# Dense products of a two-model block: three rounded matmuls over split operands replaced by plain fp32 matmuls in halves of 64 columns

## The chip, the core and the metric

The kernel runs on one core of one Trainium2 chip. The core has a matrix engine (TensorE, written PE in the profile, with its weight loads as PEld), VectorE (DVE), ScalarE (ACT), GpSimd (POOL) and SyncE (SP, which here only starts transfers). Operands lie in SBUF with 128 partitions, results of TensorE in PSUM. The metric is the device time of one execution in microseconds (us); a measurement is the median of several executions.

## What is computed

Two small transformer-like models run one after the other on a sequence of 512 tokens with 1024 channels, all in fp32:

```
first_block, layer 0: h = modulate(rmsnorm(x));  proj = h @ mix_w_in;  pool mixer + chunk attention;  x += gate * (mix @ mix_w_out)
             layer 1: h = modulate(rmsnorm(x));  zxbcdt = h @ ssm_w_in;  mamba2 scan, 8 groups;       x += gate * (g @ ssm_w_out)
             each layer then: hier_moe, 32 experts of width 128, the best 2 per token;                x += gate * ffn
final rmsnorm
second_block, layer 0: z = rms_norm(x) @ ev_w_in;  gmlp mixer + causal attention;                     x += [..] @ ev_w_out
              layer 1: s5_mixer(rms_norm(x));  g_a, g_b = split(gelu(y) @ od_w_glu);                  x += g_a * sigmoid(g_b)
              each layer then: conv_ffn (2816 wide);  x += sigmoid(rms_norm(x) @ ple_w_gate) * (p @ ple_w_proj)
```

Most of the arithmetic is in the products with weights: mix_w_in, mix_w_out, ssm_w_in, ssm_w_out, ev_w_in, ev_w_out, ffn_w_up, ffn_w_down, ple_w_gate, ple_w_proj, od_w_glu and the experts' w1, w3 and w2.

## The kernel before

Channels lie on the partitions and tokens along the row: X and the input of a product are [128, 8, 512] tiles. A *unit* is 1 MB of weights, a tile [128, 2048] that SP loads with two transfers (`load_unit`, from line 674). A unit holds 8 tiles of input channels by 256 output channels. TensorE turns it into one *pair* of PSUM banks (512 tokens each) by 16 products of 128 input channels, 128 output channels and 512 tokens (`unit_channels`, `first_unit`, `last_unit`); in `unit_tokens` (the last two units of mixin, four of evin) the weights are the moving operand, and a unit is 32 products with 256 columns each. There are 146 units outside the experts.

A product must have nearly fp32 precision, and it is made of three matmuls in fp32r, a format that TensorE takes in fewer passes but that keeps fewer bits of an operand. Each operand is split into a rounded high part and the rest: weights into WH and WL, inputs into HH and HL (FHH and FHL in the ffn, PH and PL in ple, GH and GL for the experts' rows). `mm3` (lines 527 to 531) adds high times high, high times low and low times high in PSUM.

The splitting is work of its own. For the units POOL does it (`split_unit`, lines 824 to 837: one TENSOR_SCALAR of 2048 columns, four TENSOR_TENSOR of 512). For the inputs ACT writes the high part and DVE or POOL the low one (`pool_norm` line 1126, `dve_cut` line 1051, `low` line 2814, `rest` line 1410). For the experts ACT and DVE split the weights (`act_expert_high`, `weights`) and the gathered rows (`rows`). RAW, WH and WL are rings of two units: SP may load unit u when unit u-2 is split, POOL may split it when unit u-2 is used up.

TensorE's stages in order: columns, norm and `ada` (the modulation from `c`), mixin (8 units), attention 0, mixout (4), router 0, experts 0, norm, ssm (24 units in 8 groups) and ssmout (8), router 1, experts 1, norm, evin (10), attention 1, evout (4), ffn 0 (22 units up, 12 down), ple 0 (6), s5 (8 steps), glu (8), ffn 1, ple 1, store. The experts' stage has 39 slots per layer. A slot is, on TensorE, in this order: the transposes of the next slot's 128 gathered rows (L1812), the transpose of the previous slot's hidden tile (L1832), the product with w1 and w3 (8 products of 256 columns, `mm3`), and the product of the previous slot with w2 (L1842: two matmuls of 512 columns in plain fp32, not split).

Three places use plain fp32 matmuls that matter below. L2275 (ssm scores) has a full weight tile of 128 columns and 512, 384, 256 and 128 moving columns. L1368 (attention output) has one head, so 64 weight columns, with the same four widths. L2288 (ssm heads) has two heads of 64 weight columns which go to the two halves of the PSUM partitions, again with the four widths, and its loop is written so that the two halves alternate:

```python
        for i in range(NT):
            for hd in (2 * m, 2 * m + 1):
                a = (hd % 2) * HD
                ins = nc.tensor.matmul(bank[a:a + HD, i * P:SEQ], XDT[:, i, hd * HD:hd * HD + HD], ...)
```

A plain fp32 matmul call appears as two records in the trace (both with the call's line), an fp32r one as one.

Of the kernel before, what the change touches and what calls it, by code (L numbers as in the profile page):

```python
# [20 lines left out]
P = 128  # L21
SEQ = 512
D = 1024
# [16 lines left out]
NO_ROW = 8192.0  # L40

# [100 lines left out]
class Engine:  # L142
# [29 lines left out]
    def loop(self, times, per):  # L172
        return Loop(self, times, per)


class Loop:


    def __init__(self, engine, times, per):
        self.engine, self.times, self.per = engine, times, per  # L180

    def __enter__(self):
        self.fori = self.engine.e.Fori(0, self.times)
        i = self.fori.__enter__()
        self.saved = {}
        for sem, n in self.per.items():
            entry = self.engine._entry(sem)
            self.saved[sem.name] = (entry[0], entry[1])
            entry[1] = i * n + (entry[1] + entry[0])
            entry[0] = 0  # L190
        return i

    def __exit__(self, *exc):
        if exc[0] is None:
            for sem, n in self.per.items():
                entry = self.engine._entry(sem)
                assert entry[0] == n, (sem.name, entry[0], n)
                done, before = self.saved[sem.name]
                entry[0], entry[1] = done + self.times * n, before
        return self.fori.__exit__(*exc)  # L200


# [31 lines left out]
def build(nc, t, out):  # L234
# [11 lines left out]
    HH = sb("HH", [P, KD, SEQ], F32R)  # L246

    r = ExitStack()
    HL = sb("HL", [P, KD, SEQ], F32R, r)
    r.close()  # L250
    HF = sb("HF", [P, KD, SEQ])
    RAW = sb("RAW", [P, 2, UNIT])
    WH = sb("WH", [P, 2, UNIT], F32R)
    WL = sb("WL", [P, 2, UNIT], F32R)
# [39 lines left out]
    TURN = sb("TURN", [P, 2])  # L294
# [38 lines left out]
    W2RAW = sb("W2RAW", [P, 2, D], F32, r)  # L333
    XG = sb("XG", [P, 2, D], F32, r)
    OG = sb("OG", [P, 2, D], F32, r)
    GH = sb("GH", [P, 2, KD, P], F32R, r)
    GL = sb("GL", [P, 2, KD, P], F32R, r)
# [3 lines left out]
    IDENT_R = sb("IDENT_R", [P, P], F32R, r)  # L341
    STRICT = sb("STRICT", [P, P], F32, r)
    ROUTER_WH = sb("ROUTER_WH", [P, KD, GROUPS + EXPERTS], F32R, r)
    ROUTER_WL = sb("ROUTER_WL", [P, KD, GROUPS + EXPERTS], F32R, r)
# [26 lines left out]
    r2 = region()  # L371
    DT_WH = sb("DT_WH", [P, KD, SSM_H], F32R, r2)
    DT_WL = sb("DT_WL", [P, KD, SSM_H], F32R, r2)
    r2.close()
# [22 lines left out]
    FG_WH = sb("FG_WH", [P, KD, HEADS], F32R, r)  # L397
    FG_WL = sb("FG_WL", [P, KD, HEADS], F32R, r)
# [9 lines left out]
    FHH = sb("FHH", [P, FB, SEQ], F32R, r)  # L408
    FHL = sb("FHL", [P, FB, SEQ], F32R, r)
# [3 lines left out]
    PH = sb("PH", [P, 2, SEQ], F32R, r)  # L413
    PL = sb("PL", [P, 2, SEQ], F32R, r)
# [51 lines left out]
    SHIFT_ROW = GL[:, 0].rearrange("p k n -> p (k n)").bitcast(F32)  # L466
# [20 lines left out]
    landed = [sem("unit_landed0"), sem("unit_landed1")]  # L487
    split_hi = sem("split_hi")
    split_ready = sem("split_ready")
# [14 lines left out]
    pre_ready, hi_ready, h_ready = sem("pre_ready"), sem("hi_ready"), sem("h_ready")  # L504
    norm_pre, norm_hi = sem("norm_pre"), sem("norm_hi")
    part_ready, part_used, total_ready = sem("part_ready"), sem("part_used"), sem("total_ready")
    h_released, cut_hi = sem("h_released"), sem("cut_hi")
# [25 lines left out]
    def unit_channels(pe, u, pair, xh, xl, tiles, first=True, last=True, off=0):  # L533

        s = u % 2
        pe.e.wait_ge(split_ready, off + (u + 1))
# [7 lines left out]
    def first_unit(pe, u, pair, h, off=0):  # L544

        s = u % 2
        pe.e.wait_ge(split_ready, off + (u + 1))
        for k in range(KD):
            pe.e.wait_ge(h_ready, h + k + 1)
            for m in range(2):  # L550
                c = (k * 2 + m) * P
                ins = mm3(pair[:, m, :], WH[:, s, c:c + P], WL[:, s, c:c + P], HH[:, k, :], HL[:, k, :], k == 0, k == KD - 1)
        ins.then_inc(unit_done, 1)

    def last_unit(pe, u, pair):

        s = u % 2
        pe.e.wait_ge(split_ready, u + 1)
        for k in range(KD):
            for m in range(2):  # L560
                c = (k * 2 + m) * P
                ins = mm3(pair[:, m, :], WH[:, s, c:c + P], WL[:, s, c:c + P], HH[:, k, :], HL[:, k, :], k == 0, k == KD - 1)
            if k < KD - 1:
                ins.then_inc(h_released, 1)
        ins.then_inc(unit_done, 1)

    def unit_tokens(pe, u, pair):

        s = u % 2
        pe.e.wait_ge(split_ready, u + 1)  # L570
        for tt in range(NT):
            o = pair[:, tt // 2, (tt % 2) * 256:(tt % 2) * 256 + 256]
            for k in range(KD):
                c, a = slice(k * 256, k * 256 + 256), slice(tt * P, tt * P + P)
                ins = mm3(o, HH[:, k, a], HL[:, k, a], WH[:, s, c], WL[:, s, c], k == 0, k == KD - 1)
        ins.then_inc(unit_done, 1)

    def full_pair(eng, u, p, off=0):

        eng.e.wait_ge(unit_done, off + (u + 1))  # L580
        return PAIR[p % 2]

    hh = lambda k: HH[:, k, :]
    hl = lambda k: HL[:, k, :]
# [83 lines left out]
    moe_units = {plan.u[f"moe{layer}"] + s for layer in range(2) for s in range(SLOTS)}  # L668

    def landed_count(u):  # L670

        return sum(16 if v in moe_units else 32 for v in range(u % 2, u + 1, 2))

    def load_unit(sp, first, second, off=0, u=None):

        if u is None:
            u = sp_unit[0]
            sp_unit[0] += 1
        s = u % 2
        if u >= 2 or not isinstance(off, int):  # L680
            sp.wait_ge(split_ready, off + (u - 1))
        for src, dst in (first, second):
            sp.dma_start(dst(RAW[:, s, :]), src).then_inc(landed[s], 16)

    def block_unit(w, c0, rows=KD, row0=0):
# [3 lines left out]
        part = lambda a, b: (view[:, row0 + a:row0 + b, bass.ds(c0, 256)] if not isinstance(c0, int)  # L689
                             else view[:, row0 + a:row0 + b, c0:c0 + 256],  # L690
# [3 lines left out]
    def paired_unit(w1, c1, w2, c2):  # L694

        def part(w, c, m):
            cols = slice(c, c + P) if isinstance(c, int) else bass.ds(c, P)
            return (w.rearrange("(k p) n -> p k n", p=P)[:, :, cols],
# [7 lines left out]
    def sp_load_all(engine):  # L706
# [18 lines left out]
        def ffn(layer):  # L725
            u0 = plan.u[f"ffn{layer}"]
            w = t["ffn_w_up_2"][layer]
            with sp.Fori(0, FB // 2) as i:
                for b in range(2):
                    load_unit(sp, *paired_unit(w, i * 256 + b * P, w, i * 256 + (b * P + FF)), off=i * 2, u=u0 + b)  # L730
            w = t["ffn_w_down_2"][layer]
            with sp.Fori(0, 2) as i:
                for c in range(2):
                    for j, (k0, n) in enumerate(((0, 8), (8, 8), (16, 6))):
# [3082 lines left out]
```

## Time and profile before

| | us |
|---|---|
| median of 3 runs | 2764.61 (2763.96 to 2767.06) |
| the profiled execution | 2766.05 |
| its span, from the first to the last instruction | 2764.1 |

The profile is one execution. Its page gives the busy time of each engine, the span in 40 slices with the granted clock of TensorE (PEclk, tenths of full speed; over the whole span the mean was 0.938), and groups of instructions by source line. Records of matmuls overlap, since they are pipelined and their ends are modelled; the time that a matmul costs is therefore read here from the start of one record to the start of the next. Waits name the instruction that ended an engine's idle time.

### The profile page before, as it was taken

The numbers are of one execution on the slowest core, as the hardware profiler recorded it, in microseconds if no ns is written. First come the engines' busy times: TensorE is split into PE (matmuls) and PEld (weight loads), VectorE is DVE, ScalarE is ACT, GpSimd is POOL, SyncE is SP. The second block draws the span as 40 slices with busy tenths as digits, with TensorE's granted clock in tenths as the row PEclk, the third lists the DMA queues.
The fourth block names the chain that finished last, engine by engine and source line by source line (L and its number), as shares of the span: only waits on it lengthen the run. The fifth ranks groups of instructions, "written<-read, shape, count | busy, mean of one in ns | idle before, by whom it ended". The sixth has DMA issues, their size and how long they took to land.

```text
span 2764.1 us, 36708 instructions
## 1 busy us (share of the span) xinstructions
PE 2495.0 (90%) x12718; PEld 1986.0 (72%) x12718; DVE 1801.5 (65%) x2200; ACT 964.4 (35%) x1494; POOL 1469.9 (53%) x1234
## 2 busy tenths in 40 slices
PE   4978989978999998999497789999996889999998
PEld 3754777856777776878386558888885778888887
DVE  6769866757787875667687857665137945666324
ACT  2013257742444432777312323222014631222102
POOL 4730334426555552344365126676779937666675
PEclk8977989989999998999798789999998999999999
DMA  8735569953333323899432113332241023333222
GB/s 312 261 131 205 190 241 331 325 176 92 99 99 93 98 83 116 282 337 311 141 81 80 65 54 92 105 93 89 98 125 47 32 67 94 91 103 95 95 88 84
DMA packets 319122, 386.73 MB, mean 140 GB/s; under 512 B 51578, under 2 KB 259214, under 8 KB 318902
## 3 DMA queue, kind: packets, MB, share of 16 engines
q1 hardware_dynamic: 261424, 335.84, 37.1%
q10 hardware_dynamic: 34438, 28.08, 3.3%
q0 software_dynamic: 23168, 21.59, 2.4%
q8 instruction: 57, 0.93, 0.1%
q14 instruction: 35, 0.29, 0.0%
HBM read 397.62 MB, written 55.41 MB: 164 GB/s over the span
## 4 chain that ended last, share of the span: by engine, by line
PE 35%; POOL 20%; issue 18%; DVE 14%; DMA 9%; ACT 2%; SPq 0%; ACTq 0%; POOLq 0%; DVEq 0%
POOL WL L837 14%; PE PAIR L529 6%; PE PAIR L530 5%; PE PAIR L531 5%; POOL WH L833 5%; PE PAIR L1842 4%; PE BANK L529 2%; PE BANK L530 2%; PE BANK L531 2%; DMA RAW<-in_ffn_w_up 2%; DMA RAW<-in_moe_w 2%; PE PAIR L1812 2%; DVE ADA_SUM L634 1%; PE BANK L2288 1%; DVE ADA_SUM L632 1%
## 5 line engine op out<-in xcount | busy, mean ns | idle before, releaser
L837 POOL TENSOR_TENSOR WL<-RAW,WH 128x512 fp32r<-128x512 f32 x584 | 815.1, 1426 | 12.2
L529 PE MATMUL PAIR<-HH,WH 128*128 128x512 f32 x1792 | 712.5, 398 | 56.1 <-POOL HL L1126 29.9
L530 PE MATMUL PAIR<-HL,WH 128*128 128x512 f32 x1792 | 702.6, 392 | 0.0
L531 PE MATMUL PAIR<-HH,WL 128*128 128x512 f32 x1792 | 702.1, 392 | 0.0
L832 POOL TENSOR_TENSOR TURN<-ONES 128x1 f32<-128x1 f32 x146 | 33.6, 230 | 890.0 <-PE PAIR L531 811.5
L529 PEld LDWEIGHTS PAIR<-HH,WH 128*128 128x128 f32 x1792 | 339.7, 190 | 140.9 <-issue 44.2
L530 PEld LDWEIGHTS PAIR<-HL,WH 128*128 128x128 f32 x1792 | 340.0, 190 | 71.4 <-issue 2.4
L531 PEld LDWEIGHTS PAIR<-HH,WL 128*128 128x128 f32 x1792 | 339.5, 189 | 71.8
L833 POOL TENSOR_SCALAR WH<-RAW 128x2048 fp32r<-128x2048 f32 x146 | 284.9, 1951 | 0.0
L2022 POOL DMA_INDIRECT XG<-htok_scratch,GATHER_I x78 | 107.1, 1373 | 257.3 <-PE PAIR L1812 151.3
L529 PE MATMUL BANK<-WH,GH 128*128 128x256 f32 x624 | 181.1, 290 | 0.0
L530 PE MATMUL BANK<-WL,GH 128*128 128x256 f32 x624 | 174.1, 279 | 0.0
L531 PE MATMUL BANK<-WH,GL 128*128 128x256 f32 x624 | 173.8, 279 | 0.0
L1842 PE MATMUL PAIR<-W2RAW,HT 128*128 128x512 f32 x312 | 148.0, 596 | 6.4 <-ACT HT L1884 4.7
L529 PE MATMUL PAIR<-FHH,WH 128*128 128x512 f32 x352 | 138.7, 394 | 0.0
L531 PE MATMUL PAIR<-FHH,WL 128*128 128x512 f32 x352 | 138.0, 392 | 0.0
L530 PE MATMUL PAIR<-FHL,WH 128*128 128x512 f32 x352 | 136.6, 388 | 0.0
L1949 DVE TENSOR_TENSOR WL<-RAW,WH 128x1024 fp32r<-128x1024 f32 x78 | 95.6, 1226 | 54.8 <-ACT WH L1760 54.7
L1943 DVE TENSOR_TENSOR GL<-PAIR,GH 128x1024 fp32r<-128x1024 f32 x78 | 95.5, 1224 | 50.6 <-ACT GH L1878 50.6
L2832 DVE TENSOR_TENSOR X<-PAIR,X 128x1024 f32<-128x1024 f32 x8 | 9.8, 1225 | 179.3 <-PE PAIR L531 179.3
L1812 PEld LDWEIGHTS PAIR<-IDENT,XG 128*128 128x128 f32 x624 | 83.4, 192 | 59.4 <-issue 34.3
L2794 DVE TENSOR_TENSOR PAIR<-PAIR,RSTD 128x1024 f32<-128x1024 f32 x44 | 54.2, 1232 | 109.8 <-PE PAIR L531 109.7
(530 smaller groups left out, 4841.7 us busy)
## 6 DMA issues: line engine op xcount, KB each, us to landing
RAW<-in_moe_w SPq DMA_DIRECT2D x156, 512.0 KB, 7.0
RAW<-in_ffn_w_up SPq DMA_DIRECT2D x88, 512.0 KB
W2RAW<-in_moe_w SPq DMA_DIRECT2D x78, 512.0 KB, 6.1
ADA_B<-in_ada_w SPq DMA_DIRECT2D x30, 1024.0 KB, 5.3
RAW<-in_ssm_w_in SPq DMA_DIRECT2D x48, 512.0 KB
ADA_A<-in_ada_w SPq DMA_DIRECT2D x18, 1024.0 KB, 7.7
RAW<-in_ffn_w_down SPq DMA_DIRECT2D x32, 512.0 KB
RAW<-in_ev_w_in SPq DMA_DIRECT2D x20, 512.0 KB
```

Source lines behind the costliest of these rows:

```text
L529: nc.tensor.matmul(o, wh, xh, start=start, stop=False)
L530: nc.tensor.matmul(o, wh, xl, start=False, stop=False)
L531: return nc.tensor.matmul(o, wl, xh, start=False, stop=stop)
L832: pool.tensor_tensor(TURN[:, s:s + 1], ONES[:, 0:1], ONES[:, 0:1], ALU.mult)
L833: pool.tensor_scalar(WH[:, s], RAW[:, s], 1.0, 1.0, ALU.mult, ALU.mult).then_inc(split_hi, 1)
L837: ins = pool.tensor_tensor(WL[:, s, c], RAW[:, s, c], WH[:, s, c].bitcast(F32), ALU.subtract)
L1812: ins = nc.tensor.transpose(pair[:, k // 4, (k % 4) * P:(k % 4) * P + P], rows_of(s)[:, :, k], IDENT[:])
L1842: ins = nc.tensor.matmul(pair[:, m, :], HT[:, s % 2, :], W2RAW[:, s % 2, c], start=True, stop=True)
L1943: dve.e.tensor_tensor(GL[:, s % 2].rearrange("p (b k) n -> p b (k n)", b=2), PAIR[p % 2][:], GH[:, s % 2].rearrange("p (b k) n -> p b (k n ...
L1949: dve.e.tensor_tensor(WL[:, u % 2, 0:D], RAW[:, u % 2, 0:D], WH[:, u % 2, 0:D].bitcast(F32), ALU.subtract).then_inc(w["w1_low"], 1)
L2022: pool.e.indirect_dma_start(XG[:, s % 2, :], None, htok_dram, bass.IndirectOffsetOnAxis(ap=GATHER_I[:, s:s + 1], axis=0), bounds_check=SEQ ...
L2794: dve.e.tensor_tensor(pair[:], pair[:], bcast(RSTD[:], 1, 2), ALU.mult).then_inc(w["scaled"], 1)
```

## The change

Every product with weights becomes plain fp32. `mm3` goes, and `product` takes its place: two matmul calls, one for output columns 0 to 63 and one for 64 to 127, with the same moving operand. Nothing is split any more: WH, WL, HH, HL, GH, GL, FHH, FHL, PH and PL go, and with them POOL's `split_units` and `pool_norm`, `act_expert_high`, `dve_cut` and the rest. One tile H (FH, GT, PROWS) remains. The freed room holds a ring of six units (RING) and four w2 buffers (W2_RING). SP waits for `unit_done` of six units before. Where a product's input can be read where it lies, no copy is made: G in ssmout, X in ple. In the modulated norms DVE writes X times RSTD and ACT applies gain and shift. The small products for the router, dt and the forget gate become single plain matmuls, and the router's transposes one instead of two. All loops over registers are written out. Three waits are new: SP before the s5 table BB, POOL before the strip, ACT before the copy of V0. Two pieces of `ada` in mixin move behind the token units, and the pool windows on DVE move into `dve_ada_mixin`.

```diff
-    def mm3(o, wh, wl, xh, xl, start, stop):
-
-        nc.tensor.matmul(o, wh, xh, start=start, stop=False)
-        nc.tensor.matmul(o, wh, xl, start=False, stop=False)
-        return nc.tensor.matmul(o, wl, xh, start=False, stop=stop)
+    def unit_landed(eng, u):
+
+        eng.wait_ge(landed[u % RING], 32 * (u // RING + 1))
+
+    def product(o, w, x, start, stop):
+
+        for a in (0, HD):
+            ins = nc.tensor.matmul(o[a:a + HD], w[:, a:a + HD], x, start=start, stop=stop)
+        return ins
+
+    def unit_channels(pe, u, pair, x, tiles, first=True, last=True):
+
+        unit_landed(pe.e, u)
         for m in range(2):
             for k in range(tiles):
                 c = (k * 2 + m) * P
-                ins = mm3(pair[:, m, :], WH[:, s, c:c + P], WL[:, s, c:c + P], xh(k), xl(k),
-                          first and k == 0, last and k == tiles - 1)
+                ins = product(pair[:, m, :], RAW[:, u % RING, c:c + P], x(k), first and k == 0, last and k == tiles - 1)
         ins.then_inc(unit_done, 1)
...
+        if u >= RING:
+            sp.wait_ge(unit_done, u + 1 - RING)
         for src, dst in (first, second):
-            sp.dma_start(dst(RAW[:, s, :]), src).then_inc(landed[s], 16)
+            sp.dma_start(dst(RAW[:, u % RING, :]), src).then_inc(landed[u % RING], 16)
...
-        pool.tensor_tensor(TURN[:, s:s + 1], ONES[:, 0:1], ONES[:, 0:1], ALU.mult)
-        pool.tensor_scalar(WH[:, s], RAW[:, s], 1.0, 1.0, ALU.mult, ALU.mult).then_inc(split_hi, 1)
-        pool.wait_ge(split_hi, off + (u + 1))
-        for part in range(4):
-            c = slice(part * 512, part * 512 + 512)
-            ins = pool.tensor_tensor(WL[:, s, c], RAW[:, s, c], WH[:, s, c].bitcast(F32), ALU.subtract)
-        ins.then_inc(split_ready, 1)
...
+            act.e.activation(H[:, k, :], HF[:, k, :], ACT.Identity, bias=mod(*norm_shift[n], k), scale=norm_gain[n](k)).then_inc(h_ready, 1)
-
-    def pool_norm(pool):
-
-        for k in range(KD):
-            pool.wait(norm_hi)
-            pool.e.tensor_tensor(HL[:, k, :], norm_buffer(k), HH[:, k, :].bitcast(F32), ALU.subtract).then_inc(h_ready, 1)
...
+            pe.e.wait_ge(evac[p % 2], p // 2 + 1)
+            unit_landed(pe.e, u)
+            both = RAW[:, u % RING].rearrange("p (m k n) -> p k m n", m=2, k=KD)
             for k in range(KD):
-                wh, wl = (a[:, u % 2].rearrange("p (m k n) -> p k m n", m=2, k=KD)[:, k] for a in (WH, WL))
-                ins = mm3(bank[:, 0:256].rearrange("p (m n) -> p m n", m=2), GH[:, s % 2, k, :], GL[:, s % 2, k, :], wh, wl,
-                          k == 0, k == KD - 1)
+                ins = product(bank[:, 0:256].rearrange("p (m n) -> p m n", m=2), GT[:, s % 2, k, :], both[:, k], k == 0, k == KD - 1)
             ins.then_inc(unit_done, 1)
...
             for m in range(2):
-                c = slice(m * SEQ, m * SEQ + SEQ)
-                ins = nc.tensor.matmul(pair[:, m, :], HT[:, s % 2, :], W2RAW[:, s % 2, c], start=True, stop=True)
+                ins = product(pair[:, m, :], HT[:, s % 2, :], W2RAW[:, s % W2_RING, m * SEQ:m * SEQ + SEQ], True, True)
             ins.then_inc(w["down"], 1)
...
-            dve.wait(w["rows_hi"])
-            dve.e.tensor_tensor(GL[:, s % 2].rearrange("p (b k) n -> p b (k n)", b=2), PAIR[p % 2][:],
-                                GH[:, s % 2].rearrange("p (b k) n -> p b (k n)", b=2).bitcast(F32), ALU.subtract).then_inc(evac[p % 2], 1)
...
+            dve.wait(w["rows"])
+            dve.e.tensor_copy(GT[:, s % 2].rearrange("p (b k) n -> p b (k n)", b=2), PAIR[p % 2][:]).then_inc(evac[p % 2], 1)
...
         if first == 0:
+            sp.wait_ge(unit_done, plan.u["ple0"])
             sp.dma_start(BB[:].rearrange("p a t c -> p (a t c)"), bb_dram).then_inc(w["reloaded"], 16)
...
-        split_units(pool.e, 0, 2)
+        unit_landed(pool.e, 1)
         pool_strip_dram(pool.e)
-        pool_norm(pool)
-        split_units(pool.e, 2, 4)
-        split_units(pool.e, 4, 6)
+        pool.e.wait_ge(unit_done, 4)
         pool_strip(pool.e)
```

## Rows read from the trace of the kernel before

**Rows 1.** The page: span, parts 1 and 2, TensorE and its clock.
```profile
span 2764.1 us, 36708 instructions
PE 2495.0 (90%) x12718; PEld 1986.0 (72%) x12718; DVE 1801.5 (65%) x2200; ACT 964.4 (35%) x1494; POOL 1469.9 (53%) x1234
PEclk8977989989999998999798789999998999999999
```

**Rows 2.** Busy time in stretches: us, PE, PEld, DVE, ACT, POOL, clock, DMA, GB/s.
```profile
646.00:1017.00 371.00, 369.12 (x1701) 276.82 (x1699) 285.32 (x390) 157.74 (x154) 194.09 (x158) 1.00 0.31 97
...
2104.00:2246.00 142.00, 105.73 (x1089) 91.21 (x1090) 129.29 (x130) 80.59 (x186) 111.43 (x101) 0.92 0.13 38
```

**Rows 3.** Groups by line and form: products, first of the three lines of each.
```profile
L529 PE MATMUL PAIR<-HH,WH 128*128 128x512 f32 x1792 | 712.5, 398 | 56.1 <-POOL HL L1126 29.9 <-ACT Q L1213 14.8 <-issue 3.5
...
L529 PE MATMUL BANK<-WH,GH 128*128 128x256 f32 x624 | 181.1, 290 | 0.0
...
L529 PE MATMUL PAIR<-FHH,WH 128*128 128x512 f32 x352 | 138.7, 394 | 0.0
...
L529 PE MATMUL PAIR<-WH,HH 128*128 128x256 f32 x192 | 55.8, 291 | 0.0
...
L529 PE MATMUL PAIR<-PH,WH 128*128 128x512 f32 x32 | 12.9, 403 | 3.8 <-POOL WL L837 3.8
```

**Rows 4.** Timeline of TensorE inside an ssm unit: start us, duration us, record.
```profile
699.59 0.39 PE L531 MATMUL PAIR<-HH,WL 128*128 128x512 f32 x1
```

**Rows 5.** Timeline of TensorE over one expert slot of layer 0.
```profile
484.50 0.28 PE L531 MATMUL BANK<-WH,GL 128*128 128x256 f32 x1
...
486.88 0.28 PE L531 MATMUL BANK<-WH,GL 128*128 128x256 f32 x1
487.00 1.88 PE L1842 MATMUL PAIR<-W2RAW,HT 128*128 128x512 f32 x4
488.71 1.05 PE L1812 MATMUL PAIR<-IDENT,XG 128*128 128x128 f32 x8
...
492.44 1.88 PE L1842 MATMUL PAIR<-W2RAW,HT 128*128 128x512 f32 x4
```

**Rows 6.** Timeline of TensorE: plain fp32, full width, then what follows.
```profile
717.50 2.32 PE L2275 MATMUL BANK<-CONV 128*128 128x512 f32 x8
719.66 0.59 PE L2298 MATMUL BANK<-SQ,ONES 128*128 128x512 f32 x1
```

**Rows 7.** The same for one head of 64 columns alone.
```profile
237.93 2.37 PE L1368 MATMUL PAIR<-PT,V 128*64 128x512 f32 x8
240.22 0.94 PE L645 MATMUL BANK<-ONES,ADA_SUM 128*128 128x1 f32 x7
```

**Rows 8.** The same for two heads of 64 columns that alternate.
```profile
702.99 0.39 PE L531 MATMUL PAIR<-HH,WL 128*128 128x512 f32 x1
703.31 2.37 PE L2288 MATMUL BANK<-DECAY,XDT 128*64 128x512 f32 x16
705.61 0.50 PE L529 MATMUL PAIR<-HH,WH 128*128 128x512 f32 x1
```

**Rows 9.** Waits of TensorE: engine, tile, line <- releaser: us, times, longest.
```profile
PE PAIR L529 <- POOL HL L1126: 29.9, 6, 11.2
PE BANK L645 <- DVE ADA_SUM L634: 23.1, 2, 11.9
...
PE PAIR L529 <- ACT Q L1213: 14.8, 1, 14.8
...
PE PAIR L529 <- POOL WL L837: 4.1, 3, 2.7
```

**Rows 10.** Timeline of the norm ahead of ssm: first scaling, first matmul.
```profile
624.59 2.64 DVE L1160 TENSOR_TENSOR TMP<-X,RSTD 128x512 f32<-128x512 f32 x2
...
630.95 0.77 PE L529 MATMUL PAIR<-HH,WH 128*128 128x512 f32 x1 [11.24 <-POOL HL L1126]
```

**Rows 11.** Groups of DVE in the s5 stage, 2104 to 2246 us.
```profile
L3575 DVE TENSOR_TENSOR HL<-SQ,HH 128x512 f32 (+1 forms) x7 | 5.5, 783 | 2.4 <-DVE XS L3565 2.4
```

More of the change, by code:

```diff
@@ L170, in link @@
         self.wait(self.chain)
[L172 to L200, printed above, removed]
 def column_vectors(t):
@@ L666, in build, with load_unit @@
     sp_unit = [0]
[L668 to L681, printed above, removed]
+    def load_unit(sp, first, second):
+        u = sp_unit[0]
+        sp_unit[0] += 1
+        if u >= RING:
+            sp.wait_ge(unit_done, u + 1 - RING)
         for src, dst in (first, second):
-            sp.dma_start(dst(RAW[:, s, :]), src).then_inc(landed[s], 16)
+            sp.dma_start(dst(RAW[:, u % RING, :]), src).then_inc(landed[u % RING], 16)
     def block_unit(w, c0, rows=KD, row0=0):
@@ L1259, in dve_ada_mixin @@
             dve_ada(dve, 4 * q, 4 * q + 4)
+            if q == 4:
+                for g in range(4):
+                    dve_pool_window(dve, g)
         for q in range(2, 6):
@@ L1783, in slot_bank @@
         return plan.b[f"slots{layer}"] + 2 * s + turned
-    def slot_loop(eng, first, step, per, lead=1):
-        first()
-        for s in range(lead):
-            step(None, s)
-        passes = (SLOTS - 1 - lead) // 2
-        with eng.loop(passes, per) as e:
-            for s in (lead, lead + 1):
-                step(e, s)
-        for s in range(lead + 2 * passes, SLOTS + lead):
-            step(None, s)
-    def stage(e, s, behind=0):
-        return e is not None or 0 <= s - behind < SLOTS
     def pe_moe(pe, layer):
@@ L1855, in pe_moe @@
-        slot_loop(pe, lambda: rows(None, 0), step, {gathered[0]: 16, gathered[1]: 16, w2_landed[0]: 16, w2_landed[1]: 16})
+        rows(0)
+        for s in range(SLOTS + 1):
+            if s + 1 < SLOTS:
+                rows(s + 1)
+            if s:
+                turn(s - 1)
+            if s < SLOTS:
+                up(s)
+            if s:
+                down(s - 1)
         if layer == 0:
@@ L1956, in hidden @@
             dve.e.tensor_tensor(HID[:, s % 2, :], HS[:, s % 2, :], BANK[b % 4][:, P:2 * P], ALU.mult).then_inc(bank_free[b % 4], 1)
-        def first():
-            weights(None, 0)
-            weights(None, 1)
-            rows(None, 0)
-        def step(e, s):
-            if stage(e, s, -1):
-                if s or e is not None:
-                    weights(e, s + 1)
-                rows(e, s + 1)
-            if stage(e, s):
-                hidden(e, s)
-        slot_loop(dve, first, step, {w["rows_hi"]: 2, w["silu"]: 2})
+        rows(0)
+        for s in range(SLOTS):
+            if s + 1 < SLOTS:
+                rows(s + 1)
+            hidden(s)
         if layer == 0:
@@ L2668, in pe_gmlp @@
         evin_copied(pe, 8)
-    def act_gmlp(act):
-        for g in range(4):
-            act.wait(pre_ready)
-            act.e.activation(HH[:, g, :], VSQ[:, g, :], ACT.Copy).then_inc(hi_ready, 1)
     def dve_gmlp_norm(dve):
```

864 lines of the change are left out of this document (283 added, 581 removed).

## The prediction

> **What bounds the kernel now.** I read the page first: TensorE is busy for 90% of the span, POOL for 53% and DVE for 65%, and the granted clock sinks only in a few slices [rows 1]. A busy share is an average, so the stretches come next. In the ssm stage TensorE is busy for 369.12 of 371.00 us at the full clock, DVE for 285 and POOL for 194 [rows 2]. So the large product stages are set by TensorE alone. The s5 stage is another kind: there DVE is busy for 129.29 of 142 us and TensorE waits [rows 2]. The list of waits then tells what TensorE lost elsewhere; the readers should see that few of these waits belong to the splitting: 29.9 us for POOL's low part of a normalised input, in 6 places, and 4.1 us for POOL's low weights [rows 9]. The chain of waits names POOL's weight split often, but that engine runs a unit ahead and stops for the ring, and TensorE hardly waits for it [rows 9].
>
> The question is therefore what one product costs on TensorE in the two ways, counted from start to start of its records.
>
> **Before.** In an ssm unit the record at 699.59 us is followed, 15 records later, by the one at 702.99 [rows 4, 8]: 3.40 / 15 = 0.2267 us for an fp32r matmul of 512 columns, and 3 of them make 0.680 us per product. In the expert slot the one at 484.50 is followed 21 records later by 486.88 [rows 5]: 0.1133 us at 256 columns, 0.340 us per product.
>
> **After.** The trace has the new form already. With full weight tiles of 128 columns, four plain fp32 matmuls with together 1280 moving columns take 719.66 - 717.50 = 2.16 us [rows 6], which is 0.864 us for 512 columns; the w2 product takes 488.71 - 487.00 = 1.71 us for two matmuls, 0.855 us each [rows 5]. One head of 64 weight columns alone takes 2.29 us for the same 1280 columns [rows 7], so half the width is no faster. Two heads that alternate, 16 records instead of 8, take 705.61 - 703.31 = 2.30 us [rows 8]. This is the decisive row: the two halves run side by side, and together they cost what a full tile costs, no less. `product` issues its calls in just this order, half by half. Its differences, one moving operand for both halves and long streams, have no row. I take 0.860 us at 512 columns and 0.430 at 256. The bounds are 0.855 [rows 5] and 2.30 x 512 / 1280 = 0.92, which puts all of the start and end of the head block on the products [rows 8].
>
> **The sum on TensorE.**
> 1. Products of 512 columns: 1792 + 352 + 32 = 2176 [rows 3], times 0.860 - 0.680 = 0.180: +392 us. Bounds: 0.175 gives +381, 0.24 gives +522.
> 2. Products of 256 columns: 624 + 192 = 816 [rows 3], times 0.090: +73 us. The 192 of the token units I price like the experts'.
> 3. The narrow products for router, dt and forget gate grow by some 0.18 us each, and the router's second set of transposes goes. That cancels within 2 us, and both stand in stages where DVE or a transfer ends the wait: 0.
> 4. The w2 product was plain already and becomes two halves: 0.
> 5. Changes between full tiles and halves. Before the head block the distance is 703.31 - 702.99 = 0.32 instead of 0.23 us, and block against full tiles is 2.30 against 2.16 [rows 6, 8]: 0.09 + 0.14 = 0.23 us for going in and coming out. In a slot the transposes stay full width and w1, w3 and w2 become halves, one round trip, 78 times: +18 us. In ssm the heads no longer cause one and the scores now do: 0. Bounds: 0 and twice this, +36.
>
> Together +483 us. On the fifth term, the row shows a distance that grows by 0.09 us at one edge. The Trainium skill, TensorEngine Tiling (Array Packing), Key Properties, says that changing the tiling mode drains TensorE, which speaks against this change in the experts' stage. A full drain seen as the tail that a record has beyond its distance, some 0.16 us at each of 156 edges, would be an estimate of 25 us in place of 18; the trace bears out the rule, with a smaller number.
>
> **What comes back.** All of these are waits of TensorE or DVE work where DVE sets the time.
> - First unit after a norm. From DVE's first scaling to the first matmul there are 630.95 - 624.59 = 6.36 us [rows 10]: two DVE steps, ACT and POOL's subtraction, DVE and POOL slowing each other. After it are one DVE step and one ACT step, some 1.5 us by their durations. Two modulated norms give 5 us each, the final norm, with a shorter chain, 2: 12 us. Late next is the clock: the first unit starts as cold as before.
> - POOL's low weights: 4.1 us [rows 9], all.
> - TensorE's wait for ADA_SUM in mixin, 11.9 us of the 23.1 [rows 9]: TensorE now comes some 20 us later (six units and two token units, items 1 and 2) and the pieces stand behind the token units; DVE's chain does not depend on it. 12 us.
> - The wait for Q in evin, 14.8 us once [rows 9]. ACT is held by DVE's chain over VA and the s5 tables, which does not wait for the later units. TensorE comes later by more than that. 15 us, and 5 more at a smaller wait for VSQ later in evin.
> - Attention: DVE sets it, and four low parts plus, in attention 0, the four of the pool mixer go: 8 and 5 us.
> - s5: seven low parts cost 5.5 us and 2.4 us of waiting [rows 11], and POOL's two weight splits no longer slow DVE: 10 us.
> - Entries to mixout, evout, the ple projections, the routers and the first slots, a microsecond or so each: 9 us.
>
> This makes 80 us; I would believe 40 to 140. It is little beside 483, for a plain reason: the split work of POOL, DVE and ACT lay beside TensorE's in the product stages, and taking it away gives nothing there. The deeper ring is worth nothing either, since TensorE waits for no unit's transfer in these rows, and each unit now lasts 13.8 us instead of 10.9. Instructions written out instead of loops: 0.
>
> **The new waits.** SP before the s5 table waits for the end of ffn 0, with the turning tables and glu's loads queued behind; but glu's first load must wait for a later event (the ring of six), so nothing is late. POOL before the strip waits for four units, near 110 us, with only the strip's transfer and the experts' work behind, and DVE wants the strip at 185 us. ACT's wait for a scratch store made at 7 us costs nothing.
>
> Net: 483 - 80 = +403 us. The profiled span of 2764.1 becomes 3167; outside the span the execution has 1.95 us more (2766.05), and the median of the runs lies 1.44 us under the profiled execution. The forecast for the median is 2764.6 + 403 = **3168 us**.
>
> **Rivals.**
> *A: a product costs half.* If the two halves doubled TensorE's rate, for instance because both take one stream of the same moving operand, a product would cost 0.430 us at 512 columns and 0.215 at 256: 2176 x (0.430 - 0.680) + 816 x (0.215 - 0.340) = -544 - 102 = -646. With +18, -60 of waits, and DVE as the new bound (in ssm it has 285 of 371 us), which I put at +70, the time is near 2150 us. Rows 7 and 8 speak against it: a half alone is not faster than a full tile. It decides below a product of 0.703 us, where 2176 (p - 0.680) + 816 (p/2 - 0.340) + 18 equals the 80 us that come back; from there the kernel is no slower. The Trainium skill, TensorEngine Tiling (Array Packing), Theoretical Speedup, gives up to 2 times for a dimension of at most 64; that holds against halves run one by one, and the row with two heads shows just this and no more. Chance 0.04.
> *B: long streams pay at each product.* If what the head block pays once at its edges recurs, because the weights of four records must follow each other and both halves read at once, a product costs up to 0.92: +522 and +98 for item 2 in place of 392 and 73, hence 3168 + 155 = 3323; halfway 3245. For it: twice as many weight loads per product. Against: 2.30 us over 16 records leaves no room for a cost at each. Chance 0.13.
> *C: the halves do not overlap* with a shared moving operand. Then a product costs 1.72 us: 2176 x 0.86 + 816 x 0.43 = 2222 more, 5390 us. Against: rows 8. Chance 0.02.
> *D: more comes back.* If norms, attention and s5, where DVE and POOL slow each other, gain twice what I put down, and mode changes cost nothing: 3168 - 80 - 18 = 3070. Chance 0.11.
> The forecast itself has 0.70.
>
> **How the numbers follow.** The forecast's own range is 3168 with -11 and +18 for items 1 and 5, and -60 to +40 for what comes back: 3100 to 3225. To leave out no more than 2 in 10 it reaches halfway into B and most of D: 3085 to 3260. A measurement of this kernel tells 0.2%, 5.5 us, from no change. Faster: A, 0.04. Within 0.2%: 0.01, a product between A and the forecast. Slower: 0.95.
>
> **What would show it.** In the new profile the records of a product should start in twos, a few ns apart, with 0.86 us from product to product, an ssm or ffn unit should last 13.8 us and an expert slot 5.44 + 8 x 0.09 + 0.23 = 6.4 us (the slot before is 492.44 - 487.00 [rows 5]). TensorE's share should rise above 93%, POOL's fall to what gathers, scatters and s5 take. The waits for HL, WL and Q should be gone. I am wrong by mechanism if a product costs less than 0.70 or more than 0.95 us, and by size if the waits that come back are not between 40 and 140 us.

## The result and the profile after

The changed kernel takes 3141.17 us in the median (3138.76 to 3145.11), against 2764.59 us of the kernel before: a ratio of 1.136, 95% interval 1.134 to 1.138, so 376.6 us more. The forecast was 3168 us, range 3085 to 3260. The profiled execution has a span of 3141.6 us.

The page of the changed kernel, as [rows 1]:

```profile
span 3141.6 us, 37372 instructions
...
PE 2945.1 (94%) x15942; PEld 1296.0 (41%) x15942; DVE 1259.3 (40%) x1882; ACT 693.2 (22%) x1160; POOL 266.1 (8%) x334
...
PEclk8988899989999998999898999999998999999999
```

POOL falls from 1469.9 to 266.1 us and DVE from 1801.5 to 1259.3 us, and the kernel is slower. TensorE is 450.1 us busier, and it was the engine that set the end.

Its clock is granted more often than before: in the mean over the span 0.961 of full speed, where it was 0.938. There are two levels, 1.2 and 2.4 GHz. The stretches at the lower one make 243 us of the span, where they made 345, and TensorE is busy in 151 us of them, where it was busy in 199. What this is worth is told in the next section.

The groups of products, to lay beside [rows 3] (columns as there; x6144 counts records, two halves of two records for each product):

```profile
L490 PE MATMUL PAIR<-H,RAW 128*64 128x512 f32 x6144 | 1333.1, 595 | 22.2 <-ACT H L1002 8.4 <-DVE H L960 6.6 <-ACT U L1071 5.2
L490 PE MATMUL PAIR<-FH,RAW 128*64 128x512 f32 x1408 | 302.5, 592 | 0.0
L490 PE MATMUL BANK<-RAW,GT 128*64 128x256 f32 x2496 | 290.5, 386 | 0.0
```

The 352 products of ffn down had three lines, the first of 138.7 us, before [rows 3], with records that overlap; now they take 302.5 us. From start to start the 176 of layer 0 last 151.07 us, 0.858 us each. Inside, records start in twos, 6 ns apart, one two 429 ns after the other. Stretches, as [rows 2]: the ssm stage, and the s5 stage:

```profile
662.00:1135.00 473.00, 472.22 (x2245) 171.90 (x2247) 259.43 (x400) 158.78 (x154) 0.00 (x0) 1.00 0.26 79
2365.00:2495.00 130.00, 103.54 (x1081) 89.27 (x1083) 112.35 (x122) 75.97 (x177) 79.36 (x82) 0.93 0.21 58
```

In ssm TensorE idles for 0.8 us in 473: POOL's 194 us and DVE's share of splitting are gone and have given it nothing. In s5, where DVE sets the time, the stretch became shorter.

The waits of TensorE, as [rows 9]:

```profile
PE PAIR L1659 <- DVE HTOK L1738: 34.8, 2, 19.2
...
PE BANK L599 <- DVE ADA_SUM L588: 8.6, 1, 8.6
PE PAIR L490 <- ACT H L1002: 8.4, 2, 6.6
...
PE PAIR L490 <- DVE H L960: 6.6, 1, 6.6
```

No wait for HL, WL or Q is left. Of 29.9 us for POOL's HL, 15.0 remain under the names of H, since the norm's root and scaling are still ahead; of 23.1 us for ADA_SUM 8.6 remain.

### The profile page after: what moved, and what is told of

Its sections match the earlier page's. It is cut to its first block, busy times and chain, and to the rows that moved or that the text cites. A ratio compares the mean times of both kernels' runs of the same rounds, so it can differ in the third digit from the quotient of the medians.

```text
span 3141.6 us, 37372 instructions
## 1 busy us (share of the span) xinstructions
PE 2945.1 (94%) x15942; PEld 1296.0 (41%) x15942; DVE 1259.3 (40%) x1882; ACT 693.2 (22%) x1160; POOL 266.1 (8%) x334
## 4 chain that ended last, share of the span: by engine, by line
PE 87%; DVE 5%; ACT 3%; DMA 2%; issue 2%; ACTq 1%; SPq 0%; DVEq 0%; POOLq 0%
PE PAIR L490 65%; PE BANK L490 9%; PE PAIR L1604 3%; PE BANK L1181 1%; PE BANK L2022 1%; ACTq L784 1%; PE PAIR L1213 1%; DMA W2RAW<-y_scratch 1%; PE PAIR L2962 1%; PE BANK L2009 1%; PE BANK L884 1%; PE BANK L1336 0%; PE BANK L2032 0%; DMA XTOK<-in_x 0%; PE BANK L1511 0%
## 5 line engine op out<-in xcount | busy, mean ns | idle before, releaser
L490 PE MATMUL PAIR<-H,RAW 128*64 128x512 f32 x6144 | 1333.1, 595 | 22.2 <-ACT H L1002 8.4
L490 PEld LDWEIGHTS PAIR<-H,RAW 128*64 128x64 f32 x6144 | 450.3, 138 | 885.0 <-issue 876.2
L490 PE MATMUL PAIR<-FH,RAW 128*64 128x512 f32 x1408 | 302.5, 592 | 0.0
L490 PE MATMUL BANK<-RAW,GT 128*64 128x256 f32 x2496 | 290.5, 386 | 0.0
L490 PEld LDWEIGHTS BANK<-RAW,GT 128*64 128x64 f32 x2496 | 174.0, 138 | 94.3 <-issue 16.5
L490 PEld LDWEIGHTS PAIR<-FH,RAW 128*64 128x64 f32 x1408 | 101.1, 137 | 201.0 <-issue 201.0
L1714 DVE COPY GT<-PAIR 128x1024 f32<-128x1024 f32 x78 | 95.5, 1225 | 176.2 <-PE PAIR L1604 176.2
L2459 DVE TENSOR_TENSOR PAIR<-PAIR,RSTD 128x1024 f32<-128x1024 f32 x44 | 54.2, 1233 | 274.3 <-PE PAIR L490 274.2
L490 PE MATMUL PAIR<-W2RAW,HT 128*64 128x512 f32 x624 | 147.2, 592 | 2.2 <-ACT OG L1680 2.2
L490 PE MATMUL PAIR<-G,RAW 128*64 128x512 f32 x512 | 110.6, 593 | 0.0
L490 PE MATMUL PAIR<-X,RAW 128*64 128x512 f32 x512 | 110.6, 592 | 0.0
```

Source lines behind the costliest of these rows:

```text
L490: ins = nc.tensor.matmul(o[a:a + HD], w[:, a:a + HD], x, start=start, stop=stop)
L1714: dve.e.tensor_copy(GT[:, s % 2].rearrange("p (b k) n -> p b (k n)", b=2), PAIR[p % 2][:]).then_inc(evac[p % 2], 1)
L2459: dve.e.tensor_tensor(pair[:], pair[:], bcast(RSTD[:], 1, 2), ALU.mult).then_inc(w["scaled"], 1)
```

## Where the time went, stage by stage

I took the start of the same event in both timelines, and of each distance the part that is known from prices: 0.178 us for each product of 512 columns, 0.092 for one of the experts, 0.073 for one of a token unit, 0.35 us for an expert slot (these four are derived below). What the distance did not grow by has come back.

| from - to | before, us | after, us | growth | priced | came back | forecast |
|---|---|---|---|---|---|---|
| start - first product | 59.4 | 51.1 | -8.3 | 0 | 8 | 5 |
| - scores of attention 0 | 128.2 | 132.4 | +4.2 | 22 | 18 | 12 |
| - mixout | 92.1 | 84.9 | -7.2 | 0 | 7 | 8 |
| - first slot of layer 0 | 79.7 | 88.1 | +8.4 | 11 | 3 | entries |
| - ssm | 271.6 | 305.5 | +33.9 | 42 | 8 | 5 |
| - first slot of layer 1 | 474.5 | 561.6 | +87.1 | 91 | 4 | 0 |
| - evin | 274.3 | 303.2 | +28.9 | 42 | 13 | 2 |
| - evout | 249.4 | 248.2 | -1.2 | 26 | 28 | 25 |
| - s5 (end of ple 0's first norm) | 475.3 | 589.7 | +114.4 | 120 | 5 | WL 4 |
| - glu | 141.7 | 131.2 | -10.5 | 0 | 10 | 10 |
| - end | 517.9 | 645.7 | +127.8 | 131 | 3 | entries |

The priced column sums to 486, the returns to 109 us, and their difference is the 377 us of the span and of the median. (The sums are made before rounding, and the distances are good to 0.1 us.)

Not all of the 109 us is waiting. TensorE's idle time fell from 2764.1 - 2495.0 = 269 us [rows 1] to 3141.6 - 2945.1 = 196.5, which is 73 us. The other 36 us are busy time, which grew by 450 us where the prices make 486. The forecast has no term for this. One part is the clock. In the kernel before, TensorE came to the token units of mixin after the wait of 11.2 us for ADA_SUM, and the fp32r records started 0.21 us apart until the level rose, then 0.12:

```profile
159.12 0.41 PE L530 MATMUL PAIR<-WL,HH 128*128 128x256 f32 x1
159.33 0.41 PE L531 MATMUL PAIR<-WH,HL 128*128 128x256 f32 x1
...
159.87 0.28 PE L531 MATMUL PAIR<-WH,HL 128*128 128x256 f32 x1
159.99 0.28 PE L529 MATMUL PAIR<-WH,HH 128*128 128x256 f32 x1
```

The changed kernel has no such wait there. If all busy time at the lower level took twice as long as at the higher, the 48 us less of it are worth up to 24 us; this is an estimate, and no run changed the clock alone. A second part, some of it waiting, lies in the experts' slots, which are in the forecast only for their price: in the kernel before 20 or so of them lasted 5.5 to 7.0 us instead of 5.45, and what they had above it adds up to 7.5 us over both layers. Now every slot takes 6.52.

## The experiments

**1. How deep the ring must be.** Four buffers in place of six:

```diff
-RING = 6
+RING = 4
```

> The changed kernel with four weight buffers instead of six, nothing else. Theory (the weights are never late in either kernel: before it, two buffers made TensorE wait for no load in the middle of a stage): 3141 +- 3 us, the page shows no more waits of the products for a weight DMA than the changed kernel has. Rival (two split copies needed less depth than one, and the deeper ring is what let part of the waits come back): 10 to 30 us slower than the changed kernel, with waits of the products for landed weights at the starts of the stages.

Measured: 3142.09 us, ratio 1.1354 (1.1331 to 1.1378). The ring's depth is worth nothing that can be measured, as the forecast has it; the rival falls.

**2. Halves or one full tile.** First for the experts' products alone, in their two calls, then everywhere, in `product`:

```diff
-    for a in (0, HD):
-        ins = nc.tensor.matmul(o[a:a + HD], w[:, a:a + HD], x, start=start, stop=stop)
-    return ins
+    return nc.tensor.matmul(o, w, x, start=start, stop=stop)
```

> The changed kernel, with the up, down and gate products of the experts' slots as one product of 128 columns instead of two halves. Theory (a change between halves and full width costs TensorE about 0.23 us there and back, and the 78 groups of a slot's products stand between full width transposes): 18 us faster than the changed kernel, 3123 us; 5 to 25 us as bounds. Price of a product unchanged, 0.432 us for 256 columns. Rival 1 (the round trips are hidden or free for fp32): 3141 us. Rival 2 (two halves are what makes a plain fp32 product cost 0.43 us for 256 columns, and a full one costs up to twice that): 2 x 312 products more by 0.43 us each, 3141 + 268 us.

> The changed kernel with every dense product as one plain fp32 product of 128 columns, no halves anywhere. Theory (the price of a product is its type's, and the halves only split it in two that overlap exactly): 0.858 us for 512 columns as with halves; the mode round trips of the experts go (-18 us) and two stay or come in the ssm heads (+4 us): 3127 us, 3118 to 3136. Rival 1 (the overlap of the halves hides loads of weights or gaps that a full product shows): each of 3000 products 0.01 to 0.06 us longer, 3170 to 3320 us. Rival 2 (a full product costs twice a half pair): over 5000 us.

Measured: 3117.06 us, ratio 1.1263 (1.1240 to 1.1286), with the experts' products full; 3116.50 us, ratio 1.1257 (1.1235 to 1.1279), with all. The first is 24 us faster than the changed kernel, more than the 18 forecast. The second differs from it by nothing in the median, and the 4 us expected for the ssm heads are not to be seen there; the trace has them. From the first of the 16 blocks of heads to the last it takes 372.91 us, where the changed kernel and the one with the experts' products full both take 369.79. The full tile has the same price: ffn down of layer 0 takes 151.07 us in all three kernels. So the halves buy nothing, and both rivals of each expectation fall. Where they cost is seen in one slot. TensorE's timeline of a slot of layer 0, changed kernel:

```profile
469.92 1.89 PE L490 MATMUL PAIR<-W2RAW,HT 128*64 128x512 f32 x8
471.74 1.16 PE L1604 MATMUL PAIR<-IDENT,XG 128*128 128x128 f32 x8
472.73 0.27 PE L1623 MATMUL BANK<-IDENT,HID 128*128 128x128 f32 x1
472.93 3.67 PE L490 MATMUL BANK<-RAW,GT 128*64 128x256 f32 x32
476.44 1.89 PE L490 MATMUL PAIR<-W2RAW,HT 128*64 128x512 f32 x8
```

and with the experts' products full:

```profile
471.73 1.88 PE L1632 MATMUL PAIR<-W2RAW,HT 128*128 128x512 f32 x4
473.45 1.05 PE L1604 MATMUL PAIR<-IDENT,XG 128*128 128x128 f32 x8
474.33 0.27 PE L1623 MATMUL BANK<-IDENT,HID 128*128 128x128 f32 x1
474.44 3.62 PE L1614 MATMUL BANK<-RAW,GT 128*128 128x256 f32 x16
477.90 0.59 PE L1632 MATMUL PAIR<-W2RAW,HT 128*128 128x512 f32 x1
```

The slot with halves lasts 476.44 - 469.92 = 6.52 us, the one without 477.90 - 471.73 = 6.17. The second is the slot of before, 5.44 us [rows 5], and 8 products by 0.092. The first has 0.35 us more: w2 takes 1.82 instead of 1.72, the transposes 0.99 instead of 0.88, the step from HID to the next product 0.20 instead of 0.11, the products 3.51 instead of 3.46. So 78 round trips cost 27 us. The medians give 24, and 25 against the kernel with four buffers; the intervals of the ratios are 6 us to either side, so this is no contradiction.

**3. When do two halves overlap?** In the ffn down units alone, the halves are no longer in turn. First all products of one half, then all of the other (runs of 8 products, some 6); then longer runs, then short ones. The loops are shown with `product` written out and without the switch that leaves the other units as they were:

```diff
         for m in range(2):
-            for k in range(tiles):
-                for a in (0, HD):
+            for a in (0, HD):
+                for k in range(tiles):
```

```diff
+        for a in (0, HD):
+            for m in range(2):
+                for k in range(tiles):
```

```diff
         for m in range(2):
+            for k0 in range(0, tiles, 2):
+                for a in (0, HD):
+                    for k in (k0, k0 + 1):
```

> The changed kernel with the two halves of the products of the ffn down units not in turn: all of one half's products of a unit first, then all of the other's. Theory (two halves overlap only when the next instruction goes to the other half of the array): in these units a pair costs 2 x 0.858 instead of 0.858 us, 352 products, 3141 + 302 = 3443 us. Rival (TensorE takes the next product of the same half as early as one of the other): 3141 us. The other units keep 13.73 us each in both cases.

> As the kernel whose ffn down halves stood apart, but with both output tiles of a unit behind one another in each half: 16 products (32 records) of one half, then 16 of the other; 48 changes of half in all instead of 96. Theory (one half computes its products strictly one behind the other, and only about four records, 1.66 us, run beside the other half at each change; the 96 changes of the kernel before took 96 x 1.66 = 159 us off the 604 us of a strict row and left the 444.8 us measured): these units take 604 - 48 x 1.66 = 524 us, the kernel 3289 + 80 = 3368 us. Rival (a fixed share of about a quarter overlaps however the halves are ordered): 3289 us.

> The same units, with two products (four records) of one half, then the same two of the other, and so on. Theory (up to about four records of one half can wait while the other's are started, so runs of four are hidden entirely): the units cost what they cost in strict turn, 302 us, the kernel 3141 us, at most 20 us more if the depth is a little under four. Rival (overlap needs every instruction to change the half): half of the products or more stand behind one another, 3220 us or more.

Measured: 3288.78, 3371.23 and 3145.33 us, one execution each. The groups of ffn down, in the same order:

```profile
L502 PE MATMUL PAIR<-FH,RAW 128*64 128x512 f32 x1408 | 448.6, 595 | 0.0
```

```profile
L501 PE MATMUL PAIR<-FH,RAW 128*64 128x512 f32 x1408 | 528.2, 594 | 0.0
```

```profile
L503 PE MATMUL PAIR<-FH,RAW 128*64 128x512 f32 x1408 | 302.6, 592 | 0.0
```

The first run missed both of its expectations: 148 us more, neither 302 nor 0. The rule was worked out from it afterwards, and the other two runs were expected by that rule. Its records tell why. Record after record of one half starts 429 ns behind the last; then, for about four records at the end of a run, those of the other half start beside them, 6 to 57 ns later. A run of 16 records lasts 5.207 us and not 16 x 0.429 = 6.866: each change of half hides 1.66 us. With 96 changes that is 604 - 159 = 445 us, and from their first record to the first of the next stage the units take 444.8. With 48 changes 524 us were expected and 2 x 262.24 = 524.5 measured; with runs of four records nothing is lost, 2 x 151.07 = 302 us. What in the engine sets the depth of about four is not shown. A fixed share of overlap is excluded. So `product`'s order matters, but strict turns are not needed.

**4. Is VectorE slowed by POOL's splitting?** With four buffers, POOL repeats the splitting of before on a tile of its own:

```diff
+    def ghost_split(pool, first, last):
+        for u in range(first, last):
+            unit_landed(pool, u)
+            if u >= 2:
+                pool.wait_ge(unit_done, u - 1)
...
+            pool.tensor_scalar(GHOST[:, 1], GHOST[:, 0], 1.0, 1.0, ALU.mult, ALU.mult).then_inc(ghost_done, 1)
...
+            for part in range(4):
+                c = slice(part * 512, part * 512 + 512)
+                ins = pool.tensor_tensor(GHOST[:, 1, c], GHOST[:, 0, c], GHOST[:, 0, c], ALU.subtract)
```

> The kernel with four buffers, and on GpSimd the kernel before's splitting repeated unit by unit at the same places, on a tile that nobody reads (one tensor_scalar of 2048 columns and four tensor_tensor of 512 for each unit). Theory: some of the time that came back beyond the forecast was VectorE working slower while GpSimd split (in the final norm the sums over DVE went from 13.27 to 8.93 us and from 11.06 to 7.67 us): this kernel is 15 to 30 us slower than the one with four buffers, and in the norms the DVE rows are back at their old durations. Rival (these rows became shorter for another reason, and what came back is only waits for the split itself and the mode changes of TensorE): 0 to 5 us slower, the DVE rows stay short.

Measured: 3159.45 us, ratio 1.1408 (1.1384 to 1.1432), 17 us above the kernel with four buffers (15 by the ratios, whose intervals leave 6 to 24): the lower end of what was expected. DVE's sum of squares (its group by line), before, with four buffers, and with POOL's idle work:

```profile
L1027 DVE TENSOR_TENSOR RSTD<-RSTD,SQ 128x512 f32<-128x512 f32 x42 | 53.6, 1276 | 0.6
```

```profile
L927 DVE TENSOR_TENSOR RSTD<-RSTD,SQ 128x512 f32<-128x512 f32 x42 | 29.7, 708 | 23.1 <-ACT SQ L916 21.6 <-DVE RSTD L927 0.5
```

```profile
L945 DVE TENSOR_TENSOR RSTD<-RSTD,SQ 128x512 f32<-128x512 f32 x42 | 41.6, 991 | 22.6 <-ACT SQ L934 21.0 <-DVE RSTD L945 0.5
```

The same instruction takes 1276, 708 and 991 ns. Work of POOL that nobody waits for brings half of the slowing back. The other half is not reproduced, against the expectation that the rows would be back at their old durations. A reason may be that this kernel's POOL does 930 us of such work where the one before did 1100 and also the norm's HL; no run shows it. By stage: the first product starts 4.0 us later than with four buffers, ssm 9.2, evin 14.3, evout 18.8 (these two profiled executions lie 25 us apart, the medians 17). The clock has a part in it: TensorE is busy at the lower level for 158 us where it was for 141. The theory holds in kind; some 17 of the 109 us are shown to come this way, and how many more do is not shown.

The Trainium skill, SBUF — State Buffer, "Who interferes with whom", says that a DVE operation with two inputs in SBUF contends with a GpSimd one that reads SBUF. The trace agrees in kind: the sum above has two SBUF inputs and is slowed, while the convolution step of ffn, `SQ<-PAIR,COLS,SQ`, which reads one of them from PSUM, has 749 ns in the mean in the kernel before, with four buffers and with POOL's idle work.

**5. What comes back if the products keep their price.** Behind the first product of each sum the streams are shorter, which leaves out a part of the columns:

```diff
+        if not start and x.shape[-1] != P:
+            part = {SEQ: 300 if stop and shorter[0] else 391, 256: 196}[x.shape[-1]]
+            o, x = o[:, 0:part], x[:, 0:part]
...
```

> The changed kernel with its products cut to the price that they had before: behind the first product of each sum, the 512 columns are 391 and the 256 columns of the experts 196 (the second part of the gated unit 300), so that two fp32 halves take the 0.680 and 0.340 us that three split products took. It leaves out a part of the columns of nearly all dense products. Theory (all that the change gives back comes from taking the split away, and does not depend on the products being longer): the time is that of the kernel before less what came back, 2764 - 105 + 18 for mode changes - 6 for columns cut too far = 2671 us; with the forecast's own 80 us, 2696 us. Rival (the returned time was covered only because longer products gave the other engines more time, so most of it is lost again when products are short): 2740 us or more.

Measured: 2691.47 us, ratio 0.9725 (0.9709 to 0.9741), 77.2 us under the kernel before. From start to start the products have 0.682 us (mixout, 43.66 us for 64), 0.666 in ffn down and 0.347 in the token units; against 0.680, 0.680 and 0.360 that is some 4 us too little in all. So 77 + 27 for the slots' round trips - 4 = 100 us came back, of the 109 in the changed kernel. The rival falls: the return hardly depends on longer products. Its clock is as in the changed kernel too, with TensorE busy for 149 us at the lower level. The run does not single out the missing split, since all else that the change does is in it as well, the reorders and the new norm included. The expected 2671 us was too low by 20: 9 of it are the round trips at 0.35 instead of 0.23 us, 5 the smaller return, 2 the columns; 4 are the kernel before itself, 2768.7 us beside this run.

**6. Part of the return by order alone.** The kernel before, with two reorders (DVE's pool windows, left out here, move in among its `ada` work as well):

```diff
-            if i >= 2:
+            if i in (2, 3):
...
+        for q in (4, 5):
+            pe_ada(pe, q)
...
+        act_copy_pairs(act, "evin", 4, 2, Q1, False)
...
-        act_copy_pairs(act, "evin", 4, 2, Q1, False)
```

> The kernel before with its split products, and two waits taken away by order alone: the last two products of the ada sum go behind the token units, and ScalarE copies Q of the evin pairs before the root of the norm and the spill of stage 5. Theory (in the kernel before TensorE waits 23.1 us for ADA_SUM, of which the changed kernel has 8.6, and 14.8 us for Q, of which it has none; both are matters of order and not of the split): 12 + 15 us less, 2738 us, 2733 to 2750. Rival (behind either wait stands another that is as late, since the split units are then late themselves): 2755 to 2765 us.

Measured: 2751.03 us, ratio 0.9943 (0.9926 to 0.9961): faster than both kernels, by 17.7 us and not 27. TensorE's waits now:

```profile
PE PAIR L529 <- POOL HL L1126: 30.5, 6, 11.6
...
PE BANK L645 <- DVE ADA_SUM L634: 12.3, 2, 11.9
...
PE BANK L1338 <- DVE VSQ L2694: 10.3, 1, 10.3
```

ADA_SUM is down from 23.1 to 12.3 (what is left is the other wait, ahead of the first product), and mixout starts 8.6 us earlier. The wait for Q is gone, but the one for VSQ grew from 6.5 to 10.3 us, and evout is earlier by 11 us more, not 15. Here the rival held in part: something else was nearly as late. And of the 17 us between the two spans only 3.5 are less idle time of TensorE, 265.5 us against 269. The other 13.5 are less busy time for the same products; TensorE is busy at the lower clock for 174 us where it was for 199, which is worth up to 12.5 of them by the estimate above. So the reorder hardly shortened the idle time in total, and seems to pay mostly through the clock.

## Why the prediction was right, point by point

- *What bounds the kernel.* Right. TensorE's own product time decides; 1200 us less of POOL and 540 less of DVE did not outweigh it.
- *Price of a product.* The decisive step: 0.860 us at 512 columns, read from two alternating heads [rows 8] and full tiles [rows 6]. Measured 0.858, so item 1 is 2176 x 0.178 = +388 against +392. Rival B (0.92), A (0.430) and C (1.72) are out. C's mechanism exists, though: if the halves are not in turn, a product goes up to 262.24 / 176 = 1.49 us (experiment 3).
- *256 columns.* The experts' 0.432 - 0.340 = 0.092 us is right. The term was mis-sized for the token units, priced like the experts': 64 of their products took 23.0 to 23.1 us in the kernel before, 0.360 each, and take 27.73, 0.433 each. So 192 x 0.073 = 14 and not 17 us; item 2 is 71 us.
- *Changes between halves and full tiles.* Mis-sized: 0.35 us a slot in place of 0.23, 27 us in place of 18, inside the bounds of 0 to 36. The trace of before had the right number, but the row was read one record too short. Behind the first fp32r record after the heads [rows 8] comes

```profile
705.95 0.40 PE L530 MATMUL PAIR<-HL,WH 128*128 128x512 f32 x1
```

  which is 0.34 us after 705.61 instead of 0.23. The edge behind the block costs another 0.11 us, and 0.09 + 0.14 + 0.11 = 0.34 us for going in and coming out.
  For ssm the forecast put 0, one kind of block for the other. But each of the 8 groups has two blocks of heads and one row of full width blocks (transposes, scores, sums), so 16 round trips went and 8 came: 8 x 0.34 = 2.7 of the 4 us that came back there. (One group of the kernel before was also 2.0 us longer than the others, and dt's products now cost 1.3 us more.) From block to block a group takes 42.47 us before and 50.56 now, with 48 products in each. Without them, at 0.680 and 0.858, 9.83 and 9.38 us remain. The kernel with all products full has two round trips in a group again, and 50.95 - 41.18 = 9.77 us. It has one type of matmul only, the kernel before has fp32r and plain fp32 in turn, and the two differ by 0.06 us a group. So the width is what a change costs here, and a change of type costs next to nothing. A distance at such an edge can mislead:

```profile
676.72 2.32 PE L2275 MATMUL BANK<-CONV 128*128 128x512 f32 x8
678.69 0.59 PE L529 MATMUL PAIR<-HH,WH 128*128 128x512 f32 x1
679.12 0.40 PE L530 MATMUL PAIR<-HL,WH 128*128 128x512 f32 x1
```

  The fp32r records are 0.43 us apart and not 0.23, but the first has its start inside the block before it: 676.72 + 2.16 + 0.23 = 679.11, so nothing is lost.
- *Together.* +388 + 71 + 27 = 486, against 483: the errors cancelled, which is luck.
- *What comes back.* 109 us where 80 were forecast, within 40 to 140; this is the term that makes 3141 of 3168. The list called all of it waits of TensorE or DVE work; 36 us of it are TensorE's own busy time, and the clock, which the forecast put at nothing, has up to 24 of them. Right in size: evin and attention 1 with the waits for Q and VSQ (28 against 25), s5 (10), attention 0 (7 against 8). The norm ahead of ssm did what was said: from the first scaling to the first product 1.69 us where 6.36 were [rows 10]. Too small: the stretch to evin, 13 us against 2. There I counted only HL's chain and not the sum of squares on DVE, which POOL slowed from some 708 to 1276 ns a step; from the transposes of HTOK to evin it is 22.7 us now and was 30.4, and 3 more are the slots. Too small also: mixin, 18 against 12. The wait for ADA_SUM that went there was the one of 11.2 us; the 11.9 us that the forecast names is ahead of the first product, and 8.6 of it remain. The records at the lower clock behind that wait went with it.
- *Ring, written out loops, w2, narrow products.* Put at nothing. For the ring this is shown, four buffers do as well as six; w2's halves cost 0.10 us a slot, which is in the 0.35; the others have no run of their own.
- *Rival D* (3070 us, returns twice as large and free mode changes) is out, though it leaned the right way for the returns. For the mode changes it leaned the wrong way.
- *The range* of 3085 to 3260 holds the result; the narrower 3100 to 3225 does too.
- *What would show it.* Records in twos and units of 13.8 us came as written; the slot was to last 6.4 us and lasts 6.52. TensorE has 94%.

How the 109 us divide among waits, DVE's slowing and the clock is argued from the stages and from busy time; only the 17 us of experiment 4 and the 18 of experiment 6 have been produced by themselves, the latter in the kernel before, and both contain a share of the clock.

## What to carry to other kernels

Count what the bounding engine pays for each product from start to start, and look for a row that already has the new form: four rows of the old trace gave the time of this change within 1%, and its growth, 403 for 377 us, within 7%. Work that lies beside the bounding engine gives back only its waits, the slowing of its neighbours and the cold stretches behind the waits, in which TensorE's clock is at the lower level; here that was 109 us for 1200 us of POOL, and 18 of the same kind could be had by reordering two waits without touching the products. Lay the busy time of the bounding engine beside the sum of prices: what is left over is neither wait nor product. Count changes of width by number and not by kind. Halves of a tile paid here only for the two heads that are half a tile wide; on full tiles they cost the same and add a price at a neighbour of full width.

## What the runs showed of the hardware beyond what I expected

- Plain fp32 on two halves of 64 columns costs exactly what a full tile costs, 0.858 us for 128x128 by 512 columns (151.07 us for 176 products in both forms), and three fp32r products of the same size cost 0.680.
- Records of one half run one behind the other, 429 ns each. At a change of half about four records, 1.66 us, run beside the other half; runs of four records cost no more than strict turns.
- A change between full tiles and halves and back costs 0.35 us in the slot, spread over four parts of it, and 0.34 us around the heads; changes between plain fp32 and fp32r make 0.06 us at most in an ssm group of 42.47 us.
- At the lower clock the fp32r records of 256 columns start 0.21 us apart, at the higher 0.12. With fewer waits TensorE was busy at the lower level for 151 us and not 199.
- DVE's sum of squares, with two SBUF inputs, takes 708 ns without POOL's splitting, 991 ns with the repeated one and 1276 ns in the kernel before; the convolution step, which reads PSUM and SBUF, keeps its 749 ns.
